# Moving the second residual's preparation to GpSimd and the first conv weight copies ahead of the layer norm, in a two-layer encoder trunk

### Which function is being tuned?

```python
def conv_module(x, w_pw1, b_pw1, w_dw, b_dw, g, bb, w_pw2, b_pw2):
    u = x @ w_pw1 + b_pw1
    a, gate = jnp.split(u, 2, axis=-1)
    u = a * jax.nn.sigmoid(gate)
    u = lax.conv_general_dilated(u, w_dw[:, None, :], window_strides=(1,),
                                 padding=[(CONV_WIDTH // 2, CONV_WIDTH // 2)],
                                 dimension_numbers=('NWC', 'WIO', 'NWC'),
                                 feature_group_count=D_MODEL) + b_dw
    u = jax.nn.silu(layer_norm(u, g, bb))
    return u @ w_pw2 + b_pw2

def reference(...):
    for layer in range(DEPTH):                      # DEPTH = 2
        i = layer // 2
        if layer % 2 == 0:
            m = attention_mixer(x, w_in_attn[i], w_out_attn[i], rel_bias, rpb_2d[i])
        else:
            m = conv_module(x, w_pw1[i], b_pw1[i], w_dw[i], b_dw[i], conv_ln_g[i], conv_ln_b[i],
                            w_pw2[i], b_pw2[i])
        x = layer_norm(ALPHA * x + m, ln_mix_g[layer], ln_mix_b[layer])
        f = moe(x, w_router, router_bias, w_gate[layer], w_up[layer], w_down[layer])
        x = layer_norm(ALPHA * x + f, ln_ffn_g[layer], ln_ffn_b[layer])
    return x
```

### What was edited?

- ScalarE's first copies of conv weights (slice 1) go from the end of the layer norm to its beginning, ahead of the load of the square root's table, and behind waits for all four pw1 tiles; the waits inside `conv_weight_high` go.
- The memset of `upad` and the transpose of the taps go to the beginning of VectorE's `conv()`; the memset was GpSimd's.
- The residual of layer 1 (eleven passes on 128x1024 tiles or on the vectors) is made by GpSimd during the convolution, and VectorE only waits for it.
- Gain and bias of layer 1's first norm are loaded into `ln_g` and `ln_b` after that, so `ln_g1` and `ln_b1` go.

```diff
--- before.py
+++ after.py
@@ -197,8 +197,6 @@
 
         ln_g0 = at(48, D)
         ln_b0 = at(52, D)
-        ln_g1 = at(56, D)
-        ln_b1 = at(60, D)
         ln_g = at(16, D)
         ln_b = at(20, D)
 
@@ -325,7 +323,7 @@
             "pv", "evac", "res_in",
             "dve_chain", "pool_chain", "cvec_in", "cvec_mm", "cvec_cp", "pw1_mm", "gate_sig",
             "u_ready", "conv_done", "xf2_cpV", "out_ready", "out_last", "lnf_in", "c_dev", "c_sq", "cvar_mm", "c_ve", "c_std",
-            "c_z", "c_act", "diag", "taps4", "u4_0", "u4_1", "y_zero",  "side_mm", "tap", "bpw2_in", "u_zero", "store_out", "act_chain", "passed")}
+            "c_z", "c_act", "diag", "taps4", "u4_0", "u4_1", "y_zero",  "side_mm", "tap", "bpw2_in", "xres", "store_out", "act_chain", "passed")}
 
         PER_LAYER = {
             "mo_mm": 8, "mo_read": 8, "ln_ve": NT, "ln_std": NT, "ln_done": NT, "xf_mm": 8, "xf_cp": 8, "lnp_in": 32,
@@ -1357,11 +1355,16 @@
 
 
                 for gate in range(2):
-                    filled(act, CONV + 2 * (c // 4) + gate)
                     copy(conv_w_hi[:, c % 2, gate], conv_w(slot, c, gate)).then_inc(S["w_hi"], 1)
 
             def moe_norm(l):
                 m = L[l]
+                if l == 0:
+                    m.wait(act, "w_mm", 96)
+                    for c in range(4):
+                        filled(act, CONV + c)
+                    m.wait(act, "y_add", 8)
+                    conv_weight_high(1)
                 load_table(ACT.Sqrt)
 
                 def features(t):
@@ -1395,8 +1398,6 @@
                             features_high(t - 1)
                 if l == 0:
                     features_high(NT - 2)
-                    m.wait(act, "y_add", 8)
-                    conv_weight_high(1)
                     features(NT - 1)
                     features_high(NT - 1)
                     load_table(ACT.Sigmoid)
@@ -1559,13 +1560,7 @@
             def mixer(l):
                 m = L[l]
                 if l == 1:
-                    dve.wait_ge(S["bpw2_in"], 16)
-                    L[0].wait(dve, "lnp2_in", 32)
-                    link(stt(bpw2, ln_b, ALPHA, bpw2, ALU.mult, ALU.add))
-                    for t in range(NT):
-                        link(stt(x_tok[:, t, :], x_tok[:, t, :], ALPHA, ln_g, ALU.mult, ALU.mult))
-                        last = tt(x_tok[:, t, :], x_tok[:, t, :], bpw2, ALU.add)
-                    link(last)
+                    dve.wait_ge(S["xres"], NT)
                 else:
                     dve.wait_ge(S["res_in"], 16)
                 for t in range(NT):
@@ -1580,7 +1575,7 @@
                     m.wait(dve, "mo_read", 2 * t + 2)
                     if t == 0:
                         m.wait(dve, "lnp_in", 32)
-                    norm(t, m, "ln_ve", "ln_std", "ln_done", *((ln_g0, ln_b0) if l == 0 else (ln_g1, ln_b1)))
+                    norm(t, m, "ln_ve", "ln_std", "ln_done", *((ln_g0, ln_b0) if l == 0 else (ln_g, ln_b)))
 
             def routing(l):
                 m = L[l]
@@ -1927,10 +1922,6 @@
                     dve.wait_ge(S["lnf_in"], 32)
                     for t in range(2):
                         conv_features_low(t)
-                    dve.wait_ge(S["cvec_in"], 16 * 9)
-                    link(dve.transpose(taps4_wide, crow4))
-                    dve.tensor_copy(taps4, taps4_wide.rearrange("p (b m) -> p b m", m=32)[:, :, 0:NSTEP])\
-                       .then_inc(S["taps4"], 1)
                     for t in (2, 3):
                         m.wait(dve, "xf2_mm", 2 * t + 2)
                         for k in range(4, KD):
@@ -1948,7 +1939,11 @@
                     tt(row, row, ln_b, ALU.add).then_inc(S["out_last"], 1)
 
             def conv():
-                dve.wait_ge(S["u_zero"], 1)
+                link(dve.memset(upad, 0.0))
+                dve.wait_ge(S["cvec_in"], 16 * 9)
+                link(dve.transpose(taps4_wide, crow4))
+                dve.tensor_copy(taps4, taps4_wide.rearrange("p (b m) -> p b m", m=32)[:, :, 0:NSTEP])\
+                   .then_inc(S["taps4"], 1)
                 dve.wait_ge(S["cvec_cp"], 1)
 
                 def gated(c):
@@ -2141,10 +2136,18 @@
 
             moe(0)
 
-            L[0].wait(pool, "y_mm", NT)
-            pool.memset(upad, 0.0).then_inc(S["u_zero"], 1)
-            pool.wait_ge(S["side_mm"], 8)
-            norm_params(ln_mix_g[1], ln_mix_b[1], L[1]["lnp_in"], ln_g1, ln_b1)
+            pool.wait_ge(S["bpw2_in"], 16)
+            L[0].wait(pool, "lnp2_in", 32)
+            pool.wait_ge(S["pw1_mm"], 2)
+            link(pool.tensor_scalar(ln_b, ln_b, ALPHA, None, ALU.mult))
+            link(pool.tensor_tensor(bpw2, bpw2, ln_b, ALU.add))
+            link(pool.tensor_scalar(ln_g, ln_g, ALPHA, None, ALU.mult))
+            for t in range(NT):
+                L[0].wait(pool, "xf2_mm", 2 * t + 2)
+                link(pool.tensor_tensor(x_tok[:, t, :], x_tok[:, t, :], ln_g, ALU.mult))
+                pool.tensor_tensor(x_tok[:, t, :], x_tok[:, t, :], bpw2, ALU.add).then_inc(S["xres"], 1)
+            pool.wait_ge(S["xres"], NT)
+            norm_params(ln_mix_g[1], ln_mix_b[1], L[1]["lnp_in"])
             moe(1)
             L[1].wait(pool, "lnp2_in", 32)
             for t in range(NT - 1):
```

### What does the profiler show before the change?

The page is one execution under the profiler, slowest core; times in us unless marked ns, Lnnn a source line. Parts: engine busy times, 40 slices in busy tenths (PEclk is TensorE's granted clock), DMA queues, the critical chain, the costliest instruction groups (busy, mean ns, idle before and its releaser), DMA issues.

```text
span 1255.7 us, 15191 instructions
## 1 busy us (share of the span) xinstructions
PE 1178.7 (94%) x5617; PEld 899.4 (72%) x5617; DVE 891.4 (71%) x1082; ACT 675.4 (54%) x858; POOL 156.7 (12%) x125
## 2 busy tenths in 40 slices
PE   6999999999979999999977999999989999999981
PEld 5789866655668888888867766445768888888861
DVE  5222144634599999998876886575499999889877
ACT  4222045620447887888827643230447787888841
POOL 3000000000110221222020000000110212222104
PEclk8999999999999999999997999999889999999996
DMA  9764930021549999999791362530547999999831
GB/s 272 231 216 176 367 159 1 1 101 47 189 164 346 360 377 384 389 384 382 277 375 48 93 200 66 207 148 34 201 155 292 361 368 399 378 389 389 313 148 67
DMA packets 82089, 296.80 MB, mean 236 GB/s; under 512 B 10281, under 2 KB 29401, under 8 KB 73667
## 3 DMA queue, kind: packets, MB, share of 16 engines
q1 hardware_dynamic: 64464, 256.00, 54.6%
q0 software_dynamic: 13248, 30.30, 7.0%
q10 hardware_dynamic: 4324, 9.81, 2.8%
HBM read 273.60 MB, written 34.31 MB: 245 GB/s over the span
## 4 chain that ended last, share of the span: by engine, by line
PE 85%; DVE 10%; issue 1%; ACT 1%; DMA 1%; ACTq 0%; DVEq 0%; SPq 0%
PE ps L662 79%; DVE ring_part L1740 2%; PE ps L885 2%; PE ps L770 2%; DVE x_tok L1714 2%; DVE arena L1640 1%; PE ps L906 1%; DMA arena<-in_x_dram 1%; DVE x_tok L1918 1%; DVE xgT_lo L1733 1%; PE ps L676 1%; ACTq L570 0%; DVE stats L1543 0%; DVE stats L1544 0%; DVE arena L2004 0%
## 5 line engine op out<-in xcount | busy, mean ns | idle before, releaser
L1740 DVE TENSOR_TENSOR ring_part<-ring,x_hi 128x2048 fp32r<-128x2048 f32 x96 | 219.4, 2289 | 23.7 <-ACT x_hi L1129 22.2
L1740 DVE TENSOR_TENSOR ring_part<-ring,odd_hi 128x2048 fp32r<-128x2048 f32 x92 | 210.1, 2289 | 22.9 <-ACT odd_hi L1129 22.0
L1129 ACT ACTIVATE x_hi<-ring 128x2048 fp32r<-128x2048 f32 x96 | 184.0, 1920 | 57.8 <-PE ps L662 57.8
L1129 ACT ACTIVATE odd_hi<-ring 128x2048 fp32r<-128x2048 f32 x92 | 176.5, 1920 | 48.8 <-PE ps L662 48.8
L662 PE MATMUL ps<-ring_part,xgT_hi 128*128 128x512 f32 x512 | 200.9, 392 | 0.0
L662 PE MATMUL ps<-x_hi,ring_part 128*128 128x512 f32 x512 | 141.9, 399 | 3.1 <-DVE ring_part L1476 3.1
L662 PEld LDWEIGHTS ps<-x_hi,ring_part 128*128 128x128 f32 x512 | 97.7, 192 | 27.0 <-issue 6.8
L662 PEld LDWEIGHTS ps<-ring_part,xgT_hi 128*128 128x128 f32 x512 | 97.4, 190 | 19.6
L662 PE MATMUL ps<-x_hi,xgT_hi 128*128 128x512 f32 x256 | 103.5, 404 | 6.3 <-DVE xgT_lo L1733 6.3
L662 PE MATMUL ps<-x_hi,xgT_lo 128*128 128x512 f32 x256 | 101.5, 396 | 0.0
L662 PE MATMUL ps<-ring_part,hidT_hi 128*128 128x512 f32 x256 | 99.9, 390 | 0.0
(11 more groups left out here) (239 smaller groups left out, 2109.0 us busy)
## 6 DMA issues: line engine op xcount, KB each, us to landing
ring<-in_w_gate_dram SPq DMA_DIRECT2D x32, 2048.0 KB, 12.3
ring<-in_w_up_dram SPq DMA_DIRECT2D x32, 2048.0 KB, 12.4
ring<-in_w_down_dram SPq DMA_DIRECT2D x32, 2048.0 KB, 12.2
ring<-in_w_pw_dram SPq DMA_DIRECT2D x6, 2048.0 KB, 17.9
ring<-in_w_in_attn_dram SPq DMA_DIRECT2D x5, 2048.0 KB, 15.2
Y<-zeros SPq DMA_DIRECT2D x2, 4096.0 KB, 29.8
ring<-Y SPq DMA_DIRECT2D x4, 2048.0 KB, 12.9
bias_rep<-bias_one ACTq DMA_DIRECT2D x1, 4608.0 KB, 17.8
```

Source lines behind the costliest of these rows:

```text
L1129: return act.activation(out_, in_, ACT.Copy)
L1740: tt(slot_part(base + p, 1)[:, 0, n], slot(base + p, 1)[:, 0, n], hi_half(p, h).bitcast(F32), ALU.subtract).then_inc(m["e_lo"], 1)
```

### How fast was the old version?

| what | value |
|---|---|
| median of 3 runs | 1255.25 us (1253.8 to 1257.52) |
| the profiled execution, its own time | 1257.52 us |
| its span in the trace | 1255.7 us, mean granted clock 0.97 |
| busy over the span: PE, DVE, ACT, POOL | 1178.7, 891.4, 675.4, 156.7 us |
| last sum of the expert layer to the start of the conv slices | about 657 to 691 us |
| the eight conv slices and their sums | about 691 to 829 us |
| one of ScalarE's copies of a half slice of pw1 weights | 1.04 us |
| a ScalarE table load | 1.28 us |
| GpSimd's memset of `upad` | 1.45 us, at 657.94 us |

### What was expected?

The prediction took the seam between first expert layer and convolution as serial, and TensorE as holding 690 to 798 us. Terms of 5.4 + 3 + 10, plus about 1 for the clock, gave 1274 us, range 1262 to 1282.

### What happened to the run time?

Change in run time: +1.7%.

The kernel after took 1279.62 us (median of 4 runs, 1275.23 to 1281.60) against 1256.38 us for the kernel before: a ratio of 1.017, 95% interval 1.0142 to 1.0197. That is about 21 us more by the ratio and 23 us between the two medians.

The account below looks back on a forecast made before the run.

Parts of the forecast that it names:

- The term of the moved memset and taps: In the convolution: diagonals start some 4.5 us late behind the moved memset and taps' transpose; TensorE stalls about 3 us for c=2's low weights.
- The term of the weights' wait: Seam before the convolution: ScalarE's first square root waits for all four pw1 tiles; TensorE's unbroken run starts about 5.4 us later.
- The term of GpSimd's passes: In the convolution: eleven GpSimd passes (some 25 us) slow VectorE's two-SBUF-input operations, adding 9 to 11 us of TensorE stall.
- The term of the clock: In the convolution: TensorE runs partly at a lower clock with the stalls, costing about 1 us.
- The gain: Ahead of the second mixer: about 11 us leave VectorE, but TensorE ran 27.7 us there without a break; about zero returns.

### Why was the prediction right, and which terms were mis-sized?

The prediction said slower, 1274 us with a range of 1262 to 1282. Measured were 1279.62 us, a ratio of 1.017 (1.0142 to 1.0197), about 21 us. The direction and the two main causes held. Three of its steps failed. The last weight transfer was put too early, so its term was too small (5.4 us forecast, 6.8 measured). The term of the moved memset and taps rested on a slack of VectorE that was put too small. And the lower clock cost TensorE more than forecast with the passes alone, part of which came back later, and by an estimate nothing in the whole change. The terms add up to 19.4 us (which with 1255.25 is 1274.65 us), and the seam lost 19.9 us: 6.8 us ahead of the convolution, where 5.4 were forecast, and 13.1 us inside it, where 14 were. That the sums lie so close is in part luck, as these errors cancel.

**The main cause.** The residual of layer 1, eleven GpSimd passes in one burst at the start of the convolution, holds up VectorE, and TensorE then waits for the low weights that VectorE makes. With that part alone the kernel took 1273.13 us against 1258.37 (ratio 1.0124), and TensorE stood for 10.99 us ahead of channel slice 3; with two passes fewer it stood for 6.81 us. It is the burst that costs: the same eleven passes spread over four slices gave a ratio of 0.9999. VectorE has a lead over TensorE and some slack in each slice, the pairs fit into it and the burst doesn't.

**The second cause.** ScalarE's first weight copies, moved ahead of the layer norm's square root, wait for all four pw1 tiles, though they read two. That part alone took 1266.11 us (ratio 1.0068), with TensorE's convolution 7.4 us late. With the wait for the two unread tiles taken out, and the copies left where the change puts them, the ratio was 0.9993. So it isn't the copies nor the table load behind them but the wait. Even so the whole chain stands behind it: square root, normalized row, transposes, first product.

**The term of the weights' wait, forecast 5.4 us, measured 7.4 us alone and 6.8 us in the whole change.** The step that failed is where the last transfer was put. The forecast took a DMA share of 0.69 in the stretch from 661 to 664 us for full traffic that ends near 663.2. The trace before has the landing itself. The last transfer of pw1 weights there, its start and its time from issue to landing:

```profile
L555 SPq DMA_DIRECT2D ring<-in_w_pw_dram x1: 3084/3084/3084, 647.3 to 647.3; - x1
...
DMA to landing us min/median/max: 17.9/17.9/17.9
```

It landed at 647.3 + 17.9 = 665.2 us, 2.0 us behind the forecast. The traffic at a finer grain, 660 to 666 us in 40 slices of 0.15 us (busy tenths of the 16 DMA engines), shows why a mean misleads:

```profile
DMA  9999999999999996555442233311000000000000
```

It is full to about 662.3 us only and then tapers until about 664.2 us, 1 us ahead of the landing. In the trace after, the last tile released ScalarE at 663.05 us, with the whole stage 1.94 us earlier than before; that is 665.0 us in the old trace's time. The 3.3 us of copies and table load and the little that VectorE overlaps (1.0 us) were as told.

**The term of the moved memset and taps, forecast 3 us, measured 0 without GpSimd's passes and about 2 us beside them.** With the copies and this part together the kernel took 1264.92 us (ratio 1.0065), against 1.0068 for the copies alone, and the stretch from the second channel slice to the mixer was 139.01 against 138.95 us. VectorE's gate, its first product in the convolution, ahead of the taps and the low weights, did come 4.2 us later, near the 4.5 us of the forecast. The step that failed is the lead it was set against: the forecast took 1.7 us, from both halves of slice 2's low weights being ready (700.0) to TensorE's start of the slice (701.7 us). TensorE begins with the first half, 1.2 us earlier, and the copies taken out of ScalarE's later queue had brought the gate another 1.6 us ahead (it came 5.8 us later than before, TensorE 7.4 us later). That makes a lead of some 4.5 us against a delay of 4.2 us. Beside GpSimd's passes this slack is used up: in the whole change TensorE began slice 3 39.5 us behind slice 1, with the passes alone 37.5 us, in the kernel before 26.4 us. (The 13.1 us between the first and the last of these are all that the whole change lost inside the convolution.) The 2.1 us more than with the passes alone go with a gate that came 2.6 us later behind TensorE's slice 1. So in the sum the term was not far off, but by another route than the forecast's, which is luck. The copies and the passes together without this part were not run.

**The term of GpSimd's passes, forecast 9 to 11 us of waits: TensorE waited 10.99 us with them alone and 10.75 us in the whole change.** The mechanism was as told. It was read from one tiny VectorE operation beside a GpSimd pass near the end of the old trace, and the runs show it in full: where both engines have work queued they take turns, one VectorE operation for one `tensor_tensor` pass, and seven taps of 4.72 us took 19.56 us. The eleven passes took 30 us of GpSimd's time and not 25, and VectorE's `tensor_scalar` operations, which the forecast did not count, were held up too. The place of the wait depends on small shifts: ahead of slice 3 alone (10.99 us), ahead of slice 2 in the whole change (9.18 us, and 1.57 us ahead of slice 3), as the gate came later against the passes.

**The term of the clock, forecast 1 us.** Behind the wait of 10.99 us, with the passes alone, TensorE was granted half its clock (0.52, the 1.2 GHz level for nearly all of that stretch), and four groups of three matmuls took 1.3 to 1.4 us each where one takes 0.68: 2.6 us. But 1.3 us came back at the end of the convolution, where sixteen matmuls behind a wait of 2.23 us had run in part at a clock of 0.50 before and ran at 1.00 in this run. Before, and with the passes alone:

```profile
814.11 9.27 PE L662 MATMUL ps<-arena,ones 128*128 128x512 f32 x16 [2.23 <-ACT arena L1436]
...
827.80 7.97 PE L660 MATMUL ps<-arena,ones 128*128 128x512 f32 x16 [2.23 <-ACT arena L1434]
```

So 10.99 + 2.6 - 1.3 gives the 12.3 us of that stage. In the whole change slower matmuls cost 2.1 us behind the wait ahead of slice 2 (their groups took 1.41, 1.28, 1.28 and 0.86 us). VectorE was then at work without a break up to the low weights of slice 3, and TensorE waited for these once more, so a faster clock would have made the second wait longer and brought nothing, an estimate from these rows. The sixteen matmuls took 9.21 us there, and nothing came back.

The Trainium skill, "SBUF — State Buffer", section "Who interferes with whom", says that VectorE and GpSimd share one pair of SBUF ports as an exclusive lock, that a VectorE instruction with two SBUF inputs contends with GpSimd instructions that read SBUF, and that one with at most one SBUF input outside the two-port modes doesn't. The runs agree in the main: the gate, which reads one operand from PSUM, kept its 0.75 us inside a `tensor_tensor` pass (695.10 us, the pass from 694.31 to 696.72 us, with the passes alone), while taps with two SBUF operands and low-weight subtractions were held up; `tensor_scalar` with one SBUF input was held up too (0.48 to 2.62 us with the passes spread), which the section gives for the operations that have such a mode. One place is not as that rule has it: two taps at 698.10 us took their usual 1.40 us, though GpSimd's `tensor_scalar` pass, which reads SBUF, stands in the trace from 696.81 to 699.64 us (spans of GpSimd in the profile are rough).

**The gain, forecast 0, measured 0.** Eleven microseconds of VectorE work left the way to the second mixer, but TensorE has 27.7 us of its own there before it needs a result. The run with the passes spread removes the same work from that place and hides it elsewhere, and took 1258.50 against 1258.25 us, with a last stage of 425.68 against 425.82 us.

What stays open is the last stage. From the mixer to the end it took 425.6 to 425.8 us in the kernel before and in the traces of four of the six partial changes, 428.2 and 428.3 us where the passes ran in a burst alone, and 423.3 us in the whole change. The granted clock goes with it: over 60 us beginning 60 us behind the mixer's start it was 0.86 before and 0.94 after. Over all 14 executions of the kernel after, from 1273 to 1282 us, the two shortest had a mean clock of 0.969 and the longest 0.958. Why the low stretches fall where they do isn't shown.

### What carries over to other kernels?

Work moved to GpSimd beside a busy VectorE isn't free even when GpSimd is idle. Count the VectorE operations with two SBUF sources (and here `tensor_scalar` too) that will stand beside it, add to each what one pass held up a tap here (2.1 us for a `tensor_tensor` of 128x1024), and compare the sum with VectorE's lead over the engine that it feeds; spread passes into that slack instead of running them in a burst. Two delays that each fit into a lead alone can exceed it together, so add them before the comparison. Where a wait for a transfer decides, read its landing and not a mean of the traffic. And when an operation moves ahead of others on its queue, it takes all its waits along: keep at the new place only those for what it reads.

### What did the runs show of the hardware?

VectorE and GpSimd take turns instruction by instruction: with 128x1024 GpSimd passes 2.79 us apart, each 128x512 VectorE tap took 2.79 us and not 0.7, and each pass taken away gave back 2.09 us. Beside GpSimd's `tensor_scalar` pass of the same size two taps weren't held up at all (1.40 us for both), and a VectorE operation with one source in PSUM wasn't beside a `tensor_tensor` pass (0.75 us). GpSimd was held up far less: its `tensor_tensor` passes took 2.4 to 2.7 us in pairs and mostly 2.7 to 3.3 us in the burst.
